# Meta query steps moved to the front, and the out-projection of a token tile cut into quarters, in an encoder block with 16 experts

### What does this kernel compute?

```python
h = _rmsnorm(x, norm_mix); proj = h @ w_in
na_out = neighbourhood_attention(...)                   # 8 heads, columns 0 to 511
# differential attention, 4 heads of 128 columns (512 to 1023): every query sees the keys of its own sequence
p = softmax(q @ k.T * scale); a = p[0] - lam * p[1]; o = a @ v
diff_out = _rmsnorm(o, subln, SUBLN_EPS) * (1 - lambda_init)     # over the 128 values of each head
x = x + concat([na_out, diff_out]) @ w_out              # the out-projection
h = _rmsnorm(x, norm_ffn)
affinity = softmax(h @ w_router)                        # 16 experts
gate, idx = top_k(affinity.T, cap)                      # each expert picks its rows
x = x + expert_swiglu(h[idx]) * gate
y = _rmsnorm(x, final_norm)
```

### What does the change do?

The meta steps now come first in every unit, and in the last unit the sample tiles come last. In the last unit the loads of the out-projection's first two tiles are issued in steps 8 and 9; the mean squares of the heads and their `rstd_d` are made in two parts, the first for the tiles 0 to 4 of the out-projection; the first two tiles are scaled within the unit. TensorE no longer waits for the unit's last `mix` before the first transposes of heads. Heads are turned three tiles ahead, not two, and the 48 matmuls of a tile are placed as four quarters of 12 between the transposes, the logits and the affinities. Buffers of the stage are placed elsewhere, so that the early loads meet no data in use. In ScalarE's steps the square of a finished head stands ahead of the exponentials. Cut to its core:

```diff
-def diff_steps():
-    out = [(t, P, P, 0, PT) for t in range(PT)]
-    out += [(t, P, P, PT, FULL - PT) for t in range(PT, FULL)]
-    out += [(FULL, TAIL, TAIL, PT, FULL - PT), (FULL, TAIL, N_META, 0, PT)]
-    return out
+def diff_steps(last):
+    prompt = [(t, P, P, 0, PT) for t in range(PT)]
+    sample = [(t, P, P, PT, FULL - PT) for t in range(PT, FULL)]
+    tails = [(FULL, TAIL, TAIL, PT, FULL - PT), (FULL, TAIL, N_META, 0, PT)]
+    return tails + (prompt + sample if last else sample + prompt)
...
+        FIRST = 4
...
 # DMA queue (sp)
+            def load_heads(T):
+                b, rows, row = T % 2, c_rows(T), c_tile(T) * P
+                if T >= 2:
+                    sp.wait_ge(mT_ready, T - 1)
+                for slot in range(MIXR):
+                    sp.wait_ge(mix_out[slot], 16 * stored_before(slot, last_store(T)))
+                sp.dma_start(mixs[0:rows, b, :], mix_d[row:row + rows, :]).then_inc(mixs_in[b], 16)
...
+                    if u == UNITS - 1 and s in (8, 9):
+                        load_heads(s - 8)
+                        load_residual(s - 8)
...
-            for b in range(MIXR):
-                sp.wait_ge(mix_out[b], 16 * stores(b))
             sp.wait_ge(df_sq, DS * UNITS + CREDIT)
-            for T in range(2):
-                c_loads(T)
             sp.dma_start(flip[:, :], flip_in).then_inc(flip_rows, 16)
+            for T in range(2, 4):
+                load_heads(T)
             for T in range(NT):
+                if T + 4 < NT:
+                    load_heads(T + 4)
                 if T + 2 < NT:
-                    c_loads(T + 2)
+                    load_residual(T + 2)
                 c_stores(T)
...
 # ScalarE (act)
             mix_hi(0)
+            mix_hi(1)
             squares2(0)
-            mix_hi(1)
+            mix_hi(2)
             normed(0)
             squares2(1)
             for T in range(NT):
-                if T + 2 < NT:
-                    mix_hi(T + 2)
+                if T + 3 < NT:
+                    mix_hi(T + 3)
...
 # VectorE (dve)
+                    if last and s == DS:
+                        dve.wait_ge(df_sq, u * DS + FIRST + 2 + CREDIT)
+                        head_means(0, FIRST)
+                        head_means(FULL, NT).then_inc(sub_ms, 1)
+                    if last and s == DS + 1:
+                        for T in range(2):
+                            heads_scaled(T)
...
-            dve.tensor_scalar(ms_d[:, :, :], ms_d[:, :, :], 1.0 / (P * keep2), SUB_EPS / keep2, ALU.mult, ALU.add).then_inc(sub_ms, 1)
+            head_means(FIRST, FULL).then_inc(sub_ms, 1)
...
-            dve.wait_ge(sub_rstd, 1)
...
-            for T in range(2):
-                heads_scaled(T)
-            for T in range(2):
-                mix_lo(T)
-                residual(T)
+            mix_lo(0)
             heads_scaled(2)
+            mix_lo(1)
+            heads_scaled(3)
+            residual(0)
+            mix_lo(2)
+            residual(1)
             for T in range(NT):
                 h2_columns(T)
-                if T + 2 < NT:
-                    mix_lo(T + 2)
+                if T + 3 < NT:
+                    mix_lo(T + 3)
                 softmax_rows(T)
-                if T + 3 < NT:
-                    heads_scaled(T + 3)
+                if T + 4 < NT:
+                    heads_scaled(T + 4)
...
 # TensorE (pe)
             pe.wait_ge(wo_lo_done, KD)
-            pe.wait_ge(df_mix, DS * UNITS + CREDIT)
+            pe.wait_ge(df_m, 2 * DS * UNITS)
...
+            def quarter(T, q):
+                if T < NT:
+                    project_out(T, q // 2, q % 2)
+
+            heads_to_columns(0)
+            heads_to_columns(1)
             for T in range(2):
-                heads_to_columns(T)
-                for n in range(2):
-                    project_out(T, n)
+                for q in range(4):
+                    quarter(T, q)
+                if T == 0:
+                    heads_to_columns(2)
 
             for T in range(NT):
                 h2_to_columns(T)
-                if T + 2 < NT:
-                    heads_to_columns(T + 2)
+                quarter(T + 2, 0)
+                if T + 3 < NT:
+                    heads_to_columns(T + 3)
+                quarter(T + 2, 1)
                 logits(T)
-                if T + 2 < NT:
-                    project_out(T + 2, 0)
+                quarter(T + 2, 2)
                 affinities_to_columns(T)
-                if T + 2 < NT:
-                    project_out(T + 2, 1)
+                quarter(T + 2, 3)
...
 # GpSimd (pool)
             pool.wait_ge(sub_ms, 1)
-            rsqrt(rstd_d[:, :, :].rearrange("p t u -> p (t u)"), ms_d[:, :, :].rearrange("p t u -> p (t u)"),
-                  bcast(half_neg, 0, [[0, NT * UNITS]])).then_inc(sub_rstd, 1)
+            head_rstd(FULL, NT)
+            head_rstd(0, FIRST).then_inc(sub_rstd, 1)
+            pool.wait_ge(sub_ms, 2)
+            head_rstd(FIRST, FULL).then_inc(sub_rstd, 1)
```

More of the change, by code:

```diff
@@ L260, in build @@
         mixs = R("mixs", [P, 2, D])
+        assert R.off <= late_off
+        R = Region(after_h)
         mixT_hi = R("mixT_hi", [P, 2, KD, P], f32r)
@@ L263, in build @@
         xr = R("xr", [P, 2, D])
+        assert R.off <= after_w
+        R = Region(late_off)
         x2 = R("x2", [P, 2, D])
@@ L266, in build @@
         h2T = R("h2T", [P, 2, KD, P])
-        R = Region(after_h)
         aff_all = R("aff_all", [N_EXP, NTOK])
@@ L282, in build @@
         rowT = R("rowT", [HS, 2, N_EXP])
-        assert R.off <= after_w
         R = Region(const_end)
@@ L395, in build @@
         NA = na_steps()
-        DF = diff_steps()
-        NS, DS = len(NA), len(DF)
+        DFS = [diff_steps(u == UNITS - 1) for u in range(UNITS)]
+        NS, DS = len(NA), len(DFS[0])
         ITERS = 2 * UNITS
@@ L403, in na_store, with df_store, stored_before, last_store @@
             return NT * u + n
-        def df_store(u, t):
-            return NT * UNITS + NT * u + t
+        def df_store(u, n):
+            return NT * UNITS + NT * u + max(n - 1, 0)
+        def stored_before(b, g):
+            return (g - b) // MIXR + 1
+        def last_store(T):
+            return df_store(UNITS - 1, [n for n, x in enumerate(DFS[-1]) if x[0] == c_tile(T)][-1])
         def first_token(kind, block):
@@ L457, in build @@
         first_of = [min(s for s, x in enumerate(NA) if x[0] == ct) for ct in range(3)] + [NS]
-        def stores(slot):
-            total = df_store(UNITS - 1, NT - 1) + 1
-            return (total - slot + MIXR - 1) // MIXR
         PAIRS = FULL // 2
@@ L647, in _, with load_residual @@
                             sp.dma_start(dst, mix[:, g % MIXR, :]).then_inc(mix_out[g % MIXR], 16)
+            def load_heads(T):
[5 more added lines that the diff above has]
+                sp.dma_start(mixs[0:rows, b, :], mix_d[row:row + rows, :]).then_inc(mixs_in[b], 16)
+            def load_residual(T):
+                b, rows, row = T % 2, c_rows(T), c_tile(T) * P
+                if T >= 2:
+                    sp.wait_ge(x2_ready, T - 1)
+                sp.dma_start(xr[0:rows, b, :], x_all[row:row + rows, :]).then_inc(xr_in[b], 16)
             for u in range(UNITS):
@@ L658, in _ @@
                         load_w(UNITS + u + 2, s // 4 - 1)
-                    if 0 <= s - 2 < DS and s - 2 != FULL:
-                        t, rows = DF[s - 2][:2]
-                        g = df_store(u, t)
+                    if 1 <= s - 2 < DS:
+                        t, rows = DFS[u][s - 2][:2]
+                        g = df_store(u, s - 2)
                         sp.wait_ge(df_mix, DS * u + s - 1 + CREDIT)
@@ L856, in _ @@
                         split_wq(UNITS + u + 2, s // 4 - 1)
+                    n = s - 3 - last
+                    if 0 <= n < DS:
+                        t, rows, keep, k0, kt = DFS[u][n]
+                        act.wait_ge(df_mix, u * DS + n + 1 + CREDIT)
+                        act.wait_ge(df_sq, u * DS + max(n - 1, 0) + CREDIT)
+                        apart(act)
+                        act.activation(e_sq[0:keep, n % 2, :], mix[0:keep, df_store(u, n) % MIXR, :], ACT.Square,
+                                       accum_out=ms_d[0:keep, t, u:u + 1]).then_inc(df_sq, 1)
                     if s < DS:
-                        t, rows, keep, k0, kt = DF[s]
+                        t, rows, keep, k0, kt = DFS[u][s]
                         w = kt * P + N_META
@@ L868, in _ @@
                         n = s - 1
-                        t, rows, keep, k0, kt = DF[n]
+                        t, rows, keep, k0, kt = DFS[u][n]
                         act.wait_ge(df_t, u * DS + n + 1)
@@ L874, in _ @@
                              ps[:, 4 * BANK:5 * BANK].rearrange("p (j r) -> p j r", r=P)[:, :, 0:rows]).then_inc(df_et_a, 1)
[L875 to L882, removed]
             act.wait_ge(df_sq, DS * UNITS + CREDIT)
@@ L1187, in split_wo, with head_means, heads_scaled @@
```

(44 more changed lines are left out.)

### What does the profiler show before the change?

How to read it: one execution, slowest core, us unless ns; L and a number is a source line. 1 busy time by engine, 2 the same in 40 slices (tenths; PEclk the granted TensorE clock), 3 DMA queues, 4 the chain that set the end, 5 groups by cost and what they waited for, 6 DMA issues and landing times.

```text
span 3212.6 us, 49879 instructions
## 1 busy us (share of the span) xinstructions
PE 2997.2 (93%) x19549; PEld 2798.3 (87%) x19549; DVE 1873.7 (58%) x2996; ACT 1480.1 (46%) x2506; POOL 170.8 (5%) x177
## 2 busy tenths in 40 slices
PE   7999999898987896799999999999999999999993
PEld 7888887676854775799999999999999999999993
DVE  6232345564755236567667666766766766766672
ACT  4232323333333222456556555655655655555562
POOL 1000000000001000010110100010010011011001
PEclk9999999898988997899999999999999999999996
DMA  5322221100111333577777777777877777777774
GB/s 154 98 68 70 73 62 29 31 27 25 27 60 32 121 124 106 185 229 244 225 234 236 229 232 233 228 238 226 248 224 232 238 229 232 235 229 234 227 224 174
DMA packets 637872, 528.25 MB, mean 164 GB/s; under 512 B 30757, under 2 KB 618663, under 8 KB 637651
## 3 DMA queue, kind: packets, MB, share of 16 engines
q1 hardware_dynamic: 629458, 499.46, 50.1%
q0 software_dynamic: 8192, 25.70, 3.9%
HBM read 472.36 MB, written 40.79 MB: 160 GB/s over the span
## 4 chain that ended last, share of the span: by engine, by line
PE 74%; DVE 4%; ACT 2%; issue 2%; DMA 2%; POOL 1%; SPq 0%; ACTq 0%; POOLq 0%; DVEq 0%
PE ps L1840 38%; PE ps L1841 17%; PE ps L1759 5%; PE ps L1534 5%; PE ps L1729 2%; PE ps L1666 2%; ACT e_df L864 1%; PE ps L1885 1%; PE ps L1709 1%; DVE e_df L1243 1%; PE ps L1834 1%; PE ps L1727 1%; DMA wqkv<-w_in_dram 1%; DVE x L1306 0%; DVE mixT_lo L1293 0%
## 5 line engine op out<-in xcount | busy, mean ns | idle before, releaser
L1840 PE MATMUL ps<-xe,w_hi 128*128 128x392 f32 x4096 | 1196.1, 364 | 1.6 <-DVE xe L1440 1.6
L1841 PE MATMUL ps<-xe,w_lo 128*128 128x196 f32 x4096 | 1034.4, 253 | 0.0
L1427 DVE TENSOR_TENSOR w_lo<-raw,w_hi 128x2048 fp32r<-128x2048 f32 x384 | 875.5, 2284 | 0.2 <-issue 0.2
L1841 PEld LDWEIGHTS ps<-xe,w_lo 128*128 128x128 f32 x4096 | 784.4, 192 | 0.0
L1840 PEld LDWEIGHTS ps<-xe,w_hi 128*128 128x128 f32 x4096 | 770.4, 188 | 1.9 <-DVE xe L1440 1.9
L729 ACT ACTIVATE w_hi<-raw 128x2048 fp32r<-128x2048 f32 x384 | 731.9, 1911 | 10.1 <-DMA raw<-w_down_dram 9.9
L1840 PE MATMUL ps<-hid,w_hi 128*128 128x392 f32 x2048 | 609.4, 366 | 0.0
L1841 PE MATMUL ps<-hid,w_lo 128*128 128x196 f32 x2048 | 516.8, 252 | 0.0
L1841 PEld LDWEIGHTS ps<-hid,w_lo 128*128 128x128 f32 x2048 | 391.4, 191 | 0.0
L1840 PEld LDWEIGHTS ps<-hid,w_hi 128*128 128x128 f32 x2048 | 384.5, 188 | 0.0
L1460 DVE TENSOR_TENSOR gusum<-ps,part 128x392 f32<-128x392 f32 x256 | 145.0, 566 | 396.1 <-ACT part L729 396.1
(11 more groups left out here) (182 smaller groups left out, 3183.8 us busy)
## 6 DMA issues: line engine op xcount, KB each, us to landing
raw<-w_gate_dram SPq DMA_DIRECT2D x128, 1024.0 KB, 5.2
raw<-w_up_dram SPq DMA_DIRECT2D x128, 1024.0 KB, 5.2
raw<-w_down_dram SPq DMA_DIRECT2D x128, 1024.0 KB, 5.3
wqkv<-w_in_dram SPq DMA_DIRECT2D x24, 512.0 KB, 4.4
xt<-x_all_dram SPq DMA_DIRECT2D x12, 512.0 KB, 4.8
v_na<-v SPq DMA_DIRECT2D x64, 96.0 KB, 2.3
mixed_heads<-mix SPq DMA_DIRECT2D x96, 64.0 KB
mixs<-mixed_heads SPq DMA_DIRECT2D x12, 512.0 KB, 5.2
```

Source lines behind the costliest of these rows:

```text
L1427: dve.tensor_tensor(w_lo[:, n % NW, :], raw[:, n % NRAW, :], w_hi[:, n % NW, :].bitcast(f32), ALU.subtract).then_inc(lo_done, 1)
L1840: pe.matmul(out, w_hi[:, slot, cols], x.rearrange("p h n -> p (h n)"), start=first, stop=False)
L1841: return pe.matmul(out[:, 0:SLOTS], w_lo[:, slot, cols], x[:, 0, :], start=False, stop=last)
```

### How fast was the old version?

| what | value |
|---|---|
| time, median of 3 (lowest to highest) | 3216.51 us (3214.36 to 3216.98) |
| the profiled execution: its own time, its span | 3214.47 us, 3212.6 us |
| PE, DVE, ACT, POOL busy in the span | 2997.2, 1873.7, 1480.1, 170.8 us |
| mean granted TensorE clock (1 is full) | 0.954 |
| the chain that ended last, by engine | PE 74%, DVE 4%, ACT 2%, DMA 2%, POOL 1% |

### Faster or slower?

The edit saved 1.2% of the run time.

| | before | after |
|---|---|---|
| time, median (lowest to highest), four runs each | 3216.74 us (3214.36 to 3219.07) | 3178.05 us (3175.54 to 3180.80) |
| ratio to before, 95% interval | | 0.9877 (0.9863 to 0.9892) |
| span of the profiled execution | 3212.6 us | 3175.3 us |
| PE busy, mean granted clock | 2997.2 us, 0.954 | 2978.5 us, 0.961 |

What follows compares the result with a forecast made beforehand. TensorE was taken to bound the steady out-projection, a serial chain over all engines the seam before it. Savings of 4 + 10 + 4 + 16 + 1 = 35 us took 3216.5 to 3181.5 us, range 3171 to 3197.

Steps and rivals of the forecast that it cites:

- The drain of the last unit: Last VectorE pass over logits to end of last value matmuls, 12.7 us: a sample tile of 512 keys saves 4 us.
- TensorE's idle 10.9 us: Seam before the out-projection: with tiles 0 and 1 scaled inside the unit, about 1 us left, 10 us less.
- The waits for mixT_lo: Waits of 6.4 us, mostly at out-projection tiles 0 and 1: covered by turning heads ahead, 4 us less.
- The steady periods: Out-projection, 11 periods: h2T wait hidden, 0.7 us each, and up to 1.6 in nine for the clock; together 16 us.
- If the clock falls as before, only about 22 us come off: Case for the whole kernel, clock falling as before: about 22 us off instead of 35, giving 3194 us.
- a thin stretch of transposes and logits: Steady out-projection: the clock falls after this stretch; matmuls breaking it up should keep most periods at full clock.
- Meta steps first: Attention units: putting these steps first should fill each unit a little sooner, 1 us.
- Routing and experts shift as they stand: Stages behind the out-projection: they move earlier as they stand; no gain or loss counted.

### Why was the prediction right, and which terms of it missed?

The prediction gave 3181.5 us (3171 to 3197); the measured time is 3178.05 us, 38.7 us less than before where 35 were forecast. The main cause is the steady out-projection: its 11 tile periods, from the residual of the second tile to that of the last, took 188.8 us before and 165.0 us after. TensorE no longer waits in the first ten of them, and its granted clock stays at 1.00 there (0.88 in the last). In the trace before, nine of the eleven periods have 0.90: a part of each ran at the lower of the two levels (1.2 and 2.4 GHz), and matmuls of 512 columns followed one another every 0.43 us instead of every 0.23. The other large part is the seam, where TensorE's idle time went from 10.9 to 1.8 us.

- **The drain of the last unit, forecast 4 us from a step with half the keys: the size was right, half of the cause was missed.** From the last VectorE pass over logits to the end of the value matmuls it took 7.5 us instead of 12.7, 5.3 less. But before, the last 8.3 us of it ran at a granted clock of 0.50, and after, all of it at 1.00, which the forecast did not reckon with. The kernel with the quarters put back in pairs (24 matmuls behind the logits, 24 behind the affinities) has the same attention code and the same short last step, and in its trace the clock was down here: its last eight value matmuls took 2.08 us instead of 1.16, and the stretch 10.1 us. So about 2.6 us come from the shorter step and 2.6 from the clock; why the clock fell there in one trace, no run shows. The slow end cost little in that kernel, since TensorE then had no idle time left before the transposes of heads: from the last pass to these it was 10.0 us instead of 9.3. The whole last unit took 83.7 us instead of 87.9, 83.6 to 83.9 in seven of the eight other kernels that kept this step last, and 87.8 in that one: the other 1.5 us arose ahead of the last pass, where its clock was also lower at two places.
- **TensorE's idle 10.9 us, forecast to shrink by 10: right in mechanism, 9.1 measured.** GpSimd's power operation took 8.66 us for 52 columns, and 3.90 us for the 20 that the first tiles need, 3.1 us of it before the last value matmul ended. With the late loads, the single power operation and TensorE's wait for the last `mix` put back, and nothing else, the kernel took 3185.4 us, 7.4 us more, and had the 10.9 us again. That is 1.7 us less than the idle time, within the scatter of the attention stage.
- **The waits for mixT_lo, forecast 4 us from turning heads ahead: right in size, but one third is the clock.** From the first transposes of heads to the residual of the second tile it took 28.5 us instead of 33.2. Of these 4.7 us the waits are 3.1: they were 4.8 us here and are 1.7. The rest is mainly the clock: before, some 20 of the wide matmuls followed one another every 0.43 us, eight of them after a wait of 3.6 us, and after only four. The third of the old waits, 1.6 us, stood in the first steady period and is gone too.
- **The steady periods, forecast 16 us: the mechanism was right, the term was too small.** It is 23.8 us. The forecast had 0.7 us for the wait in eleven periods, which is 7.7, and so only 8.3 of the 14.4 us that nine slow periods at 1.6 us each would give; in ten of the eleven periods the clock then stayed at 1.00. And 15.1 us were the best period it could see (15.8 less the wait); each is 14.69 us long, since from the start of the logits to the next wide matmul it is 1.70 us where it was 2.07 at full clock. Nine times 1.6 us for the clock and eleven times 1.15 for the wait and this gap are 27 us; VectorE's top-k takes back some 4 to 5, as told below, and what is left comes mainly from the first period (18.3 us before, 13.9 after).
- **"If the clock falls as before, only about 22 us come off": a wrong sum.** By the forecast's own terms 35 less those 8.3 us are 26.7, so 3190 us and not 3194. With the quarters put back in pairs, where the clock fell again, the kernel took 3191.4 us.
- **Why the clock fell: half right.** The prediction spoke of a thin stretch of transposes and logits. Undoing only the placement of the quarters brought 0.90 back in seven of nine periods (17.17 us each, 3191.4 us in all). But 4.3 us of transposes and logits without a wait kept the clock at 1.00. What had to be added was TensorE's wait of 0.70 us inside the stretch, for the turned normed rows that VectorE copies out for the logits (`h2T`): with eight useless transposes put into that wait, and the quarters still in pairs, the clock stayed at 1.00, periods were 15.57 us, and the kernel took 3180.0 us, 11.4 us less than without the useless work. A wait is not sufficient, though: two of the nine periods kept the clock with the same wait, as two of eleven did before; and with the transposes of heads moved away, the stretch was as long (4.4 us), 1.57 us of it idle, and the clock fell in only two of eight periods. So the wait was needed for the clock to fall in the steady periods, and both the change and the useless transposes take it away; why the clock falls in most periods with one placement of the wait and in few with another, no run settles. The Trainium skill, TensorE: Matmul & The Clock Gate, section "A second HAM failure mode: psum-queue depth-cycling", describes a bf16 kernel in which TensorE's short idle times between groups of matmuls come often enough that the clock goes to and fro. The order with 0.70 us idle and a clock of 0.90 agrees; the order with 1.57 us idle and mostly 1.00 shows that it need not happen.
- **Meta steps first, forecast 1 us: not there.** With the old order put back in three of the four units the kernel took 3179.2 us, within scatter of 3178.05. The sum of the three units was 423.3 and 427.0 us with the old order, 423.7 and 426.8 us with the new.
- **"Routing and experts shift as they stand": wrong at their edge.** VectorE's early top-k rounds, four a tile at about 2.2 us each, were hidden in periods of 17.2 to 17.4 us; in periods of 14.7 us they delay the residuals of the last two tiles. From the third last residual to the last one it is 33.65 us, where two periods less the transposes of heads, which the last no longer has, are 28.5. About 5 us are given back there. This is read from the traces; no run took these rounds away.

This is VectorE at the two residuals of the changed kernel and at the one before them (start us, us, idle time before it). The first waits for TensorE's matmuls, as all did before; the other two have no idle time before them, since VectorE comes straight from the top-k:

```profile
1178.95 1.23 DVE L1337 TENSOR_TENSOR x<-ps,xr 128x1024 f32<-128x1024 f32 x1 [4.12 <-PE ps L1791]
...
1198.53 1.21 DVE L1337 TENSOR_TENSOR x<-ps,xr 128x1024 f32<-128x1024 f32 x1
...
1212.60 1.21 DVE L1337 TENSOR_TENSOR x<-ps,xr 128x1024 f32<-128x1024 f32 x1
```

That the total came out 3.7 us from the forecast is in part luck, since what missed has opposite signs: the steady periods gave 7.8 us more than forecast, and the stretch ahead of the last unit was 4.8 us longer in the trace after than before. At least 3.5 us of that are scatter: the three units ahead of it differ by as much between executions of the same order.

### What carries over to other kernels?

Where the clock of TensorE falls in most periods of a loop, look for the short wait that stands among transposes and other narrow matmuls, and put independent wide matmuls between the producer of that wait and its consumer; here one piece of 24 did as much as two of 12 (3178.4 and 3178.05 us), and even useless transposes in the wait paid (3191.4 to 3180.0 us). At a seam between stages, split a slow serial operation by what the first tiles need, and issue their loads ahead (7.4 us here for both together). When a loop gets shorter, work that an off-path engine did for free in it may come onto the path: sum it against the new period. And before a difference of 0.1% between two traces is explained, see how far traces of unchanged code differ.

### What did the runs show of the hardware?

- TensorE's clock fell in seven of nine periods with a wait as short as 0.70 us, which stood in a stretch of about 4.4 us without wide matmuls; with 1.57 us of waiting in a stretch of the same length it fell in only two of eight. Stretches as long without a wait (24 transposes and 16 narrow matmuls, 4.3 us; 4.4 us in another order) kept it at 1.00 in all periods looked at. In the kernel with the quarters in pairs the matmuls that followed went from 0.23 us apart to 0.43 us for about 3.5 us, which made periods 1.6 us longer (15.57 to 17.17 us).
- Adding work made the kernel faster: 8 transposes more in most tiles, 3191.4 to 3180.0 us.
- GpSimd's power operation took 8.66 us for 52 columns, 5.41 us for 32, 3.90 us for 20 in two instructions, and about 0.6 us for one column: about 0.16 us for each further column.
- The same three units of attention took 423 or 427 us from one execution to another, with the same work and in either order; this scatter of 0.1% of the whole is as large as the smaller terms of the sum.
- The end of the last unit ran at a granted clock of 1.00 in one kernel and near 0.54 in another with the same attention code, which made the stretch from the last VectorE pass over logits to the end of the value matmuls 2.6 us longer (7.5 and 10.1 us).
